# A first feed-forward net with seven block products for eight, a down pass of its own, and weight sums on GpSimd

## The diff under test

The first net becomes `up_first` and `down_first`. The token half of z and the weights are taken as 2 x 2 blocks: the inner pair i (its g and its v block) and the two halves of the model width for the weights (A11, A12, A21, A22), the halves of the width and of the tokens (640 each) for z. Pairs 0 and 1 (HEAD = 2) are made as before; for pairs 2 to 21 seven products of the blocks and of their sums (S1 to S4, T1 to T4) stand for eight. Each of the seven is made twice, for 320 tokens of each half (p = 0, 1), with four blocks of width and three matmuls. The sums of z and the sums of weight quarters are made by GpSimd; VectorE splits the weights and forms the four results out of PSUM. V goes to DRAM for all 22 pairs, and a down pass of 132 chunks (44 for each of the token pieces of 512, 512 and 256) reads it back, accumulates over all 22 blocks in PSUM, and loads the down weights once for each piece. The column sums for layer 1 move into the down pass. The attention becomes a block of its own (`middle`), behind a barrier, with its first loads and norm pieces made in the down pass. The diff is cut to the core:

```diff
 def front(nc, m):
-    norm2, norm1 = Pieces(nc, m, "n01", 0, 1, TOK, m.ztmp_p), Pieces(nc, m, "n10", 1, 0, TOK, m.ztmp_t)
-    att = attention(nc, m, norm1)
-    up = ffn(nc, m, 0, TOK, norm2, norm1, att)
+    first_places(nc, m)
+    m.landed = [m.sem(f"landed{k}") for k in range(KD)]
+    m.norm1 = Pieces(nc, m, "n10", 1, 0, TOK, m.ztmp_t, sem=m.kept_sem)
+    m.start = attention_start(nc, m)
+    norm2 = SummedPieces(nc, m, "n01", 0, 1, TOK, None)
+    down = down_first(nc, m, m.norm1, m.start)
+    up = up_first(nc, m, norm2, down)
     pr = rg_out(nc, m, norm2, up)
     rg = rglru(nc, m, pr)
-    pr.prev, up.prev, att.prev, att.bias_made = rg, pr, up, rg.bias_made
-    in_turn(nc, [rg, pr, up, att])
+    pr.prev, up.prev, down.prev, m.start.prev = rg, pr, up, down
+    in_turn(nc, [rg, pr, up, down])
+def middle(nc, m):
+    in_turn(nc, [attention(nc, m, m.norm1, m.start)])
...
-def ffn(nc, m, l, ntok, norm, tail, nxt):
...
+class FirstSlots:
+    PAGES = (2, 0, 1, 3, 6, 4, 7, 5, 8)
+    MADE = (A11, A22, S1, S2, A12, S3, S4)
+    USED = (A11, S2, A12, S3, S1, S4, A22)
+    def __init__(self):
+        free = [(page, None) for page in self.PAGES]
+        self.page, self.freed_by = {}, {}
+        for i in range(HEAD, KF):
+            for x in self.MADE:
+                self.page[i, x], self.freed_by[i, x] = free.pop(0)
+            for x in self.USED:
+                free.append((self.page[i, x], (i, x)))
+        self.left = dict(free)
...
+def up_first(nc, m, norm, nxt):
...
+    SETS = ((4, 5, 6), (7, 0, 1))
+    HEAD_BANK = (0, 1, 2, 3, 4, 5, 6, 7, 0, 1, 2, 3)
...
+    def slot_free(eng, key):
+        page, by = slots.page[key], slots.freed_by[key]
+        if by is not None:
+            eng.wait_ge(prod_done, number(by[0], 1, by[1]))
+        elif page in RAW_LOW:
+            eng.wait_ge(w_low, RAW_LOW[page])
+        else:
+            eng.wait_ge(first_done, PAGE_DONE[page])
...
+    def bank(i, p, x):
+        a, b, c = SETS[p]
+        return {A11: a, A12: a, S4: a, S2: b, S3: b, A22: b, S1: c}[x]
...
+        def snap(i, p):
+            act.wait_ge(prod_done, number(i, p, A11))
+            if (i, p) != ROUNDS[0]:
+                act.wait_ge(formed, FORMED.index((*ROUNDS[ROUNDS.index((i, p)) - 1], "c21")) + 1)
+            nc.scalar.activation(m.f_snap[:, :], out_of(i, p, A11), ACT.Copy).then_inc(snapped, 1)
+        def c11(i, p):
+            act.wait_ge(prod_done, number(i, p, A12))
+            act.wait_ge(g_conv, i)
+            nc.scalar.activation(m.f_U[0][:, COLS * p:COLS * p + COLS], out_of(i, p, A12), ACT.Copy).then_inc(c11_done, 1)
+        def mid_v(i):
+            if i < HEAD:
+                act.wait_ge(evac, (6, 12)[i])
+            else:
+                act.wait_ge(formed, FORMED.index((i, 1, "c21")) + 1)
+            if i > 0:
+                act.wait_ge(v_out, 16 * i)
+            nc.scalar.activation(m.f_V[:, :], m.f_U[1][:, :], ACT.Identity, scale=fw(1, i, "v"), bias=fw(3, i, "v")).then_inc(v_mid, 1)
+        def mid_g(i):
+            if i < HEAD:
+                act.wait_ge(evac, (3, 9)[i])
+            else:
+                act.wait_ge(formed, FORMED.index((i, 1, "c12")) + 1)
+                act.wait_ge(c11_done, 2 * (i - HEAD) + 2)
+            if i > 0:
+                act.wait_ge(v_ready, i)
+            nc.scalar.activation(m.f_G[:, :], m.f_U[0][:, :], ACT.Identity, scale=fw(1, i, "g"), bias=fw(3, i, "g")).then_inc(g_mid, 1)
...
+        for i in range(HEAD, KF):
+            if i > HEAD:
+                mid_v(i - 1)
+                snap(i, 0)
+                silu(i - 1)
+            else:
+                snap(i, 0)
+                copy_out(11)
+                mid_v(1)
+                for k in range(4):
+                    t4_high(k)
+            if i + 1 < KF:
+                split_high(act, i + 1, A11)
+            else:
+                nxt.early_scalar(act, 0)
+            c11(i, 0)
+            if i + 1 < KF:
+                split_high(act, i + 1, A22)
+            snap(i, 1)
+            if i + 1 < KF:
+                split_high(act, i + 1, S1)
+            c11(i, 1)
+            if i + 1 < KF:
+                for x in (S2, A12, S3, S4):
+                    split_high(act, i + 1, x)
+            else:
+                nxt.early_scalar(act, 1)
+            mid_g(i)
+    def gpsimd(gp):
+        def sum_of(i, x):
+            in0, in1, op = {S1: (raw(i, "A21"), raw(i, A22), ALU.add), S2: (slot(m.f_S, i, S1), raw(i, A11), ALU.subtract),
+                            S4: (raw(i, A12), slot(m.f_S, i, S2), ALU.subtract), S3: (raw(i, A11), raw(i, "A21"), ALU.subtract)}[x]
+            if x == S1:
+                landed(gp, i, "A21")
+                landed(gp, i, A22)
+            elif x == S2:
+                landed(gp, i, A11)
+            elif x == S4:
+                landed(gp, i, A12)
+            if (i, x) != SUMS[0]:
+                gp.wait_ge(summed, SUMS.index((i, x)))
+            slot_free(gp, (i, x))
+            nc.gpsimd.tensor_tensor(slot(m.f_S, i, x), in0, in1, op).then_inc(summed, 1)
+        for k in range(4):
+            gp.wait_ge(norm.shifted, 2 * KD + k + 1)
+            nc.gpsimd.tensor_tensor(m.f_T1S[:, k, :], Z("12", k), Z("11", k), ALU.subtract).then_inc(t_sum, 1)
+        for k in range(4):
+            gp.wait_ge(norm.shifted, 2 * KD + 4 + k + 1)
+            gp.wait_ge(norm.low, KD + k + 1)
+            gp.wait_ge(t_sum, k + 1)
+            nc.gpsimd.tensor_tensor(Z("11", k), Z("22", k), m.f_T1S[:, k, :], ALU.subtract).then_inc(t_sum, 1)
+            gp.wait_ge(norm.low, KD + 4 + k + 1)
+            gp.wait_ge(t_sum, 5 + 2 * k)
+            nc.gpsimd.tensor_tensor(Z("21", k), Z("21", k), Z("11", k), ALU.subtract).then_inc(t_sum, 1)
+        for i, x in SUMS:
+            sum_of(i, x)
...
+        def bank_free(i, p, x):
+            r = ROUNDS.index((i, p))
+            if x == A11:
+                if r < 2:
+                    pe.wait_ge(evac, (5, 8)[r])
+                else:
+                    pe.wait_ge(formed, FORMED.index((*ROUNDS[r - 2], "c12")) + 1)
+            elif x == A12:
+                pe.wait_ge(snapped, r + 1)
+            elif x == S4:
+                pe.wait_ge(c11_done, r + 1)
+            elif x == S2:
+                if r < 2:
+                    pe.wait_ge(evac, (6, 9)[r])
+                else:
+                    pe.wait_ge(formed, FORMED.index((*ROUNDS[r - 2], "c21")) + 1)
+            elif x == S1:
+                if r < 2:
+                    pe.wait_ge(evac, (7, 10)[r])
+                else:
+                    pe.wait_ge(formed, FORMED.index((*ROUNDS[r - 2], "c22")) + 1)
+            else:
+                pe.wait_ge(formed, FORMED.index((i, p, {S3: "s16", A22: "u3"}[x])) + 1)
+        def product_of(i, p, x):
+            pe.wait_ge(w_low, SPLITS.index((i, x)) + 1)
+            bank_free(i, p, x)
+            if (i, p) == ROUNDS[0] and x in (S1, S2, S3, A22):
+                pe.wait_ge(t_low, {S1: 4, S2: 8, S3: 12, A22: 16}[x])
+            wH, wL = slot(m.f_H, i, x), slot(m.f_L, i, x)
+            fresh = x in (A11, S2, S1, S4)
+            for k in range(4):
+                zH, zL = moving(x, k, p)
+                w = slice(k * P, (k + 1) * P)
+                for n, (wt, z) in enumerate(((wH, zH), (wH, zL), (wL, zH))):
+                    ins = nc.tensor.matmul(out_of(i, p, x), wt[:, w], z, start=(fresh and k == 0 and n == 0), stop=(k == 3 and n == 2), skip_group_check=True)
+            ins.then_inc(prod_done, 1)
...
+        def low(i, x):
+            dve.wait_ge(w_high, SPLITS.index((i, x)) + 1)
+            dve.wait_ge(summed, SUMS.index((i, {A11: S3, A22: S1, S1: S2, S2: S4, A12: S4, S3: S3, S4: S4}[x])) + 1)
+            nc.vector.tensor_tensor(slot(m.f_L, i, x), slot(m.f_S, i, x), slot(m.f_H, i, x).bitcast(F32), ALU.subtract).then_inc(w_low, 1)
+        def form(i, p, name, kind, h, in0, x):
+            at = HALFT * h + COLS * p
+            dst = m.f_U[kind][:, at:at + COLS]
+            dve.wait_ge(prod_done, number(i, p, x))
+            nc.vector.tensor_tensor(dst, dst if in0 is None else in0, out_of(i, p, x), ALU.add).then_inc(formed, 1)
+        def behind(i, p, name):
+            dve.wait_ge(formed, FORMED.index((i, p, name)) + 1)
+        def s16(i, p):
+            dve.wait_ge(snapped, ROUNDS.index((i, p)) + 1)
+            form(i, p, "s16", 0, 1, m.f_snap[:, :], S2)
+        def u3(i, p):
+            form(i, p, "u3", 1, 1, m.f_snap[:, :], S3)
+        def x12(i, p):
+            behind(i, p, "s16")
+            form(i, p, "x12", 0, 1, None, S1)
+        def c22(i, p):
+            behind(i, p, "u3")
+            form(i, p, "c22", 1, 1, None, S1)
+        def c12(i, p):
+            behind(i, p, "x12")
+            form(i, p, "c12", 0, 1, None, S4)
+        def c21(i, p):
+            form(i, p, "c21", 1, 0, m.f_snap[:, :], A22)
+        order = Order(dve, taps_order)
+        def taps_g(i):
+            dve.wait_ge(g_mid, i + 1)
```

(217 more changed lines are left out.)

1255 lines of the change are left out of this document (657 added, 598 removed).

## The computation

```python
def conv_ffn(z, w_up, conv_w, conv_b, w_down):
    u = dwconv(z @ w_up, conv_w, conv_b, FFN_CONV // 2)
    g, v = jnp.split(u, 2, axis=-1)
    return (jax.nn.silu(g) * v) @ w_down
...
        xl = xl + mods[2] * yl
        zl = modulate(rmsnorm(xl, norm2_g[l]), mods[3], mods[4])
        xl = xl + mods[5] * conv_ffn(zl, ffn_w_up[l], ffn_conv_w[l], ffn_conv_b[l], ffn_w_down[l])
        if need_ctx:
            ...
            xc = xc + cmods[5] * conv_ffn(zc, ffn_w_up[l], ffn_conv_w[l], ffn_conv_b[l], ffn_w_down[l])
```

## The kernel as it stood

| | us |
|---|---|
| median of three runs | 2883.98 (2881.82 to 2887.42) |
| profiled execution, its own time | 2880.96 |
| its span | 2879.2 |
| TensorE busy | 2831.8 |
| VectorE busy | 1696.1 |
| ScalarE busy | 1137.8 |
| GpSimd busy | 619.4 |
| VectorE busy from 590 to 1530 us, the stretch of the first net | 600.62 of 940.00 |
| GpSimd busy in that stretch | 47.43 |
| a gate (V by G, 1280 columns) on VectorE | 1.492 |
| a copy of 1280 columns on ScalarE (hH from V) | 1.278 |
| a 512-column split on VectorE while GpSimd made a sum, in the second net | 1.46 |
| that sum on GpSimd | 2.04 |

### Profiler output for the unedited kernel

How to read it: one execution, slowest core, us unless ns; L and a number is a source line. 1 busy time by engine, 2 the same in 40 slices (tenths; PEclk the granted TensorE clock), 3 DMA queues, 4 the chain that set the end, 5 groups by cost and what they waited for, 6 DMA issues and landing times. The chain is left out here.

```text
span 2879.2 us, 39269 instructions
## 1 busy us (share of the span) xinstructions
PE 2831.8 (98%) x15789; PEld 2371.7 (82%) x15789; DVE 1696.1 (59%) x2364; ACT 1137.8 (40%) x1500; POOL 619.4 (22%) x483
## 2 busy tenths in 40 slices
PE   8999999999999999999999999999999999999999
PEld 6888887878888888888887888888787788887888
DVE  7677666276766656665656045545638888885111
ACT  6676874141122121112224244444525444444331
POOL 3322230200000000000014344433424000005653
PEclk9999999999999999999999999999999999999999
DMA  9544434112122222222103443333433222227442
GB/s 341 148 116 113 119 86 169 55 52 66 55 63 66 74 81 66 81 74 74 52 30 98 143 122 93 85 92 82 123 126 103 81 88 85 76 69 261 156 139 72
DMA packets 300084, 293.31 MB, mean 102 GB/s; under 512 B 43763, under 2 KB 260178, under 8 KB 297856
## 3 DMA queue, kind: packets, MB, share of 16 engines
q1 hardware_dynamic: 284576, 236.45, 27.0%
q0 software_dynamic: 15296, 54.35, 6.1%
q10 hardware_dynamic: 32, 0.01, 0.0%
HBM read 241.29 MB, written 46.47 MB: 100 GB/s over the span
## 5 line engine op out<-in xcount | busy, mean ns | idle before, releaser
L758 PE MATMUL ps<-zH,wH 128*128 128x512 f32 (+1 forms) x1392 | 494.4, 355 | 2.0 <-DVEq L2552 2.0
L758 PE MATMUL ps<-zL,wH 128*128 128x512 f32 (+1 forms) x1392 | 492.9, 354 | 0.0
L758 PE MATMUL ps<-zH,wL 128*128 128x512 f32 (+1 forms) x1392 | 492.5, 354 | 0.0
L758 PEld LDWEIGHTS ps<-zH,wH 128*128 128x128 f32 x1392 | 263.2, 189 | 47.1 <-issue 7.8
L758 PEld LDWEIGHTS ps<-zL,wH 128*128 128x128 f32 x1392 | 263.3, 189 | 36.4
L758 PEld LDWEIGHTS ps<-zH,wL 128*128 128x128 f32 x1392 | 263.1, 189 | 36.6
L4157 POOL TENSOR_TENSOR slotL<-slotS,slotH 128x512 fp32r<-128x512 f32 x88 | 125.0, 1429 | 451.4 <-ACT slotH L4087 451.4
L2571 DVE SCALAR_TENSOR_TENSOR res<-ps,mod,res 128x1024 f32<-128x1024 f32 (+1 forms) x160 | 134.1, 880 | 102.1 <-PE ps L758 94.7
L2212 POOL DMA_DIRECT2D modw<-in_mod_w_dram x24 | 21.3, 886 | 764.7 <-DVE acc L2662 764.7
L2972 POOL TENSOR_SCALAR S<-S,rowstat 128x608 f32<-128x608 f32 (+1 forms) x63 | 136.0, 2158 | 199.3 <-DVE rowstat L3267 199.3
L3179 ACT ACTIVATE S<-S,rowstat 128x640 f32<-128x640 f32 (+1 forms) x128 | 103.5, 809 | 144.2 <-DVE rowstat L3262 144.2
(11 more groups left out here) (452 smaller groups left out, 6822.2 us busy)
## 6 DMA issues: line engine op xcount, KB each, us to landing
modw<-in_mod_w_dram POOLq DMA_DIRECT2D x40, 1024.0 KB, 5.8
wraw<-in_ffn_w_up_dram SPq DMA_DIRECT2D x77, 512.0 KB, 4.0
slotS<-in_ffn_w_down_dram SPq DMA_DIRECT2D x88, 256.0 KB, 2.8
wraw<-in_na_w_in_dram SPq DMA_DIRECT2D x32, 512.0 KB, 4.1
bias<-scratch_bias SPq DMA_DIRECT2D x512, 32.0 KB, 1.8
wraw<-in_ffn_w_down_dram SPq DMA_DIRECT2D x22, 512.0 KB, 3.4
scratch_h<-V SPq DMA_DIRECT2D x22, 512.0 KB, 2.6
scratch_xT<-res SPq DMA_DIRECT2D x16, 512.0 KB, 5.5
```

Of the source, the lines that this page charges most:

```text
L758: last = nc.tensor.matmul(ps[:, slot * SLOT + c:slot * SLOT + c + n], w(k), r(k)[:, c:c + n], start=(k == 0 and i == 0), stop=(k == K - 1 ...
```

## A guess before measuring

TensorE was taken to bound the kernel where the change acts. Matmul saving, waits, and start and down-pass costs summed as -61 + 39 + 10 = -12 us, giving 2872 us, range 2832 to 2914.

## Measured

Run time went up by 4.6%.

The changed kernel takes 3017.26 us (median of four runs, 3014.76 to 3019.21) against 2882.9 us before (four runs): 1.0463 times the time before, 95% interval 1.0445 to 1.0481. It is 134 us slower; the forecast was 12 us faster, with a range that ended at 2914 us. The profiled execution took 3014.76 us, its span is 3012.8 us.

The account below looks back on a forecast made before the run.

Parts of the forecast that it names:

- The step that failed: Down pass: it keeps its matmuls and their column counts, so it gains nothing.
- "a few" us: New barrier and the down pass's 256-column chunks: they cost a few us more, size not given separately.
- the saving: Up products, pairs 2 to 21: matmuls fall from 549 us to 488 us, 61 us less.
- the way it is lost in the up products: Up products: late splits and formings before c21 make TensorE wait 1.4 to 2.5 us per pair, 28 to 50 us over twenty.
- The strongest other way: Up products: GpSimd and VectorE contention costs 4 us a pair, 80 us, ending at 2913 us; slower by over 0.2%: 0.34.

## Afterwards

### Why the prediction was wrong

**The main cause: the column sums of layer 1's modulation, moved into the down pass, where VectorE shares its way to SBUF, the memory that the engines work in, with GpSimd's weight splits.** Before, the 32 sums lay over 765 us of the old net, GpSimd was busy for 46 of 933 us, and every one of the 224 operations took 483 to 487 ns. After, they lie over 293 us in which GpSimd splits the down weights, and take 700 and 794 ns on average, 3782 ns at the longest: the 74 that ran beside a GpSimd operation took 1279 ns on average, the other 150 483 to 489 ns. TensorE's program has a transpose of each pair of sums between the down products, so it stood 73 us, up to 13.5 us at a time. With seven of the eight operations of each sum left out, and nothing else changed, the kernel took 2941.5 us instead of 3017.3: 76 us of the 134. With all sums made and only GpSimd's splits of the down weights left out (ScalarE wrote a copy in their place), the operations took 503 and 534 ns, the waits for them fell to 33.6 us, and the kernel took 2959.3 us (one execution): 58 us. So most of the price is the meeting of the two engines. The rest is not that the sums are too many for VectorE: in that run, where two sums fell into three chunks, the transposes waited only once, 1.7 us, in 56 us. Of the 33.6 us, 15.0 came after VectorE had stood 12.93 us for the reload of the residual, and 15.2 where it waited for the next token piece of the gated values from DRAM and split it, each time with a sum behind it in its program. With seven of the eight operations of each sum left out, three waits of 15.7 us in all stayed at these same places.

That it is the way to memory, and not the engine, shows in what was spared: VectorE's 240 formings in the up products, of which one input lies in PSUM, took 473 to 491 ns; 20 of them ran beside a GpSimd operation, and these took 487 to 491 ns. The 140 splits there, with both inputs in SBUF, took 1248 ns on average where they met GpSimd (39 of them) and 676 to 693 ns where they didn't.

The Trainium skill, SBUF — State Buffer, section "SBUF: two separate sides", says that a VectorE operation with two SBUF inputs and a GpSimd operation that reads SBUF take one port pair by an exclusive lock, for a whole instruction, and the other fully blocks. The trace agrees in which operations are held up. By that rule one of 0.48 us that finds GpSimd at work would last up to some 1.8 us, with the 1.3 us of a GpSimd operation ahead of it (an estimate from the page's rule and the trace's durations). The mean of 1279 ns lies within that, but the longest, 3782 ns, met two GpSimd operations in a row, 1272 and 1265 ns, and lasted 0.8 us longer than these two and its own 0.485 us together, which one lock for one instruction does not give.

**The step that failed.** The prediction took the down pass to keep its matmuls and so to gain nothing, and put "a few" us on its 256-column chunks and the new barrier together. The matmuls were indeed the same, 302 us at their pace. The pass lasted 435 us, 133 us more. The prediction costed VectorE and GpSimd with care in the up products and never made the same list for the down pass, although the change moves 224 VectorE operations into it. The list would have shown that nothing was to spare: a sum takes 0.35 + 3.61 us undisturbed, two belong to each of the first eight steps, and a step is three chunks of 12 x 0.227 = 2.7 us. That is 7.9 us of sums in 8.2 us, before the adds, the splits of the gated values and GpSimd's blocking. Undisturbed, the sums just fitted, as the run without GpSimd's splits showed; there was no room for an operation that GpSimd held up or for a wait of VectorE for a load.

**The clock.** The waits cost more than their length. TensorE's granted clock, 1.00 over the net before, was 0.70 and 0.68 on average in the two stretches with the longest waits, between its levels of 1.2 and 2.4 GHz:

```profile
1280.00:1306.00 26.00, 10.23 (x41) 8.25 (x41) 15.53 (x23) 4.19 (x7) 10.18 (x9) 0.70 0.40 140
1420.00:1437.00 17.00, 3.46 (x17) 2.53 (x15) 16.50 (x24) 6.59 (x12) 6.51 (x6) 0.68 0.58 196
```

Over the down pass it was 0.90, and 0.97 without the sums. The 435 us are 302 us of matmuls, some 88 us of waits (the sums' 73, the rest at the pass's start, its norm and its splits), and 45 us in which matmuls ran late, at the lower clock and behind the waits; that last part is a remainder, not a measurement.

**What was right: the saving and the way it is lost in the up products.** Seven products for eight were forecast to save 61 us of matmul, at 0.145 us for 320 columns; measured 0.146, 57 us. Waits of 28 to 50 us were forecast over the twenty pairs, from one chain: the split of A11 waits for GpSimd's S3, seven splits and five formings then stand before c21, and mid_v, the snapshot and taps_g come after. Measured 58 us: 50 in the twenty pairs' repeated waits, for the snapshot, for s16 and before A22, and one of 6.5 and one of 1.4 us besides. The timeline of one pair of the changed kernel shows that chain:

```profile
967.48 1.30 POOL L3174 TENSOR_TENSOR f_slotS<-f_slotS,f_raw21b 128x512 f32<-128x512 f32 x1 [2.20 <-PE ps L3227]
...
968.88 2.40 DVE L3290 TENSOR_TENSOR f_slotL<-f_slotS,f_slotH 128x512 fp32r<-128x512 f32 x2 [4.47 <-POOL f_slotS L3174]
969.26 1.46 POOL L3174 TENSOR_TENSOR f_slotS<-f_slotS,f_slotS 128x512 f32<-128x512 f32 x1 [0.49 <-PE ps L3227]
...
975.80 0.48 DVE L3297 TENSOR_TENSOR f_Uv<-f_snap,ps 128x320 f32<-128x320 f32 x1
976.68 1.44 ACT L3077 ACTIVATE f_V<-f_Uv,vec 128x1280 f32<-128x1280 f32 x1
976.80 3.27 DVE L789 SCALAR_TENSOR_TENSOR f_G<-f_Ug,vec,f_G 128x1023 f32<-128x1023 f32 x4 [0.53 <-ACT f_G L3087]
978.02 0.41 ACT L3063 ACTIVATE f_snap<-ps 128x320 f32<-128x320 f32 x1
...
978.58 0.39 PE L3227 MATMUL ps<-zH,f_slotH 128*128 128x320 f32 x1 [1.25 <-ACT f_snap L3063]
...
980.29 0.49 DVE L3297 TENSOR_TENSOR f_Ug<-f_snap,ps 128x320 f32<-128x320 f32 x1 [0.21 <-DVE f_G L789]
...
980.92 0.39 PE L3227 MATMUL ps<-zH,f_slotH 128*128 128x320 f32 x1 [0.35 <-DVE f_Ug L3297]
```

VectorE stands 4.47 us until S3 is made (967.48), the two splits take 2.40 us beside the next sum instead of some 1.3, and c21 comes at 975.80. With the sums on VectorE instead of GpSimd the kernel took 2997.4 us, 20 us less: the part of the change that gives them to GpSimd costs time by itself. With the snapshot put before mid_v it took 3018.5 us: that link of the chain costs nothing, because s16 behind taps_g is late as well, and TensorE waits for the later of the two. The up products lasted 568 us, 76 us above their 492 us of matmul; the waits account for 58, and the other 18 were not measured by themselves. So the up products alone, at 568 us against some 549 us for the same products by the paces of the kernel before (an estimate), already lost what they had saved.

**The strongest other way.** The prediction's strongest way to a slower kernel was contention of GpSimd and VectorE, at 4 us a pair in the up products and 2913 us. It named the contention rightly and looked for it in one place only. Moving GpSimd's sums there to VectorE gave 20 us, 1 us a pair; in the down pass, leaving out GpSimd's splits gave 58 us.

**What stays open.** With the sums left out, the weight sums on VectorE and the snapshot first, the kernel still took 2924.1 us, 41 us more than before. Its up products of 551 us and its down pass of 366 us stand 59 and 64 us over their matmuls. Cutting the sums' loads to a quarter as well, with the sums left out, gave 4 us, so it is not these loads. The reload of the residual, for which VectorE stood 9.86 us in the changed kernel, and the read of the gated values stand before the waits that stayed without GpSimd's splits and without most of the sums, but no run took them away, so their price is open. Another place for the transposes was not tried either.

### What to carry to other kernels

When a change moves work to another stage, make the list of every engine for the stage that receives it, by the durations of the trace and in the time that the stage has, even if its matmuls are the same. Two engines that share a way to memory can't be costed by their sums of busy time: an operation of VectorE with its inputs in SBUF pays the rest of GpSimd's instruction, one that reads PSUM did not here. And work for TensorE that depends on a side job belongs far behind that job in its program, since one late transpose holds up all products behind it and the clock with them. The same goes for VectorE: a side job behind a wait for a load is late by that wait.

### What the runs showed of the hardware

- VectorE's operations with two SBUF inputs of 256 columns went from 485 ns to 1279 ns on average and as much as 3782 ns beside GpSimd; the first operation of a sum, with one SBUF input, from 346 ns to as much as 1639 ns. Formings of 320 columns with one input in PSUM took 487 to 491 ns beside GpSimd, and 473 to 490 ns otherwise.
- In place of GpSimd's splits, copies on ScalarE took 632 ns each (median), and VectorE's sums fell to 503 and 534 ns on average. Those that still ran long met GpSimd's adds for the norm, which stayed.
- A matmul of 320 columns in a stream with a weight load each started every 0.146 us, on the line between 256 columns (0.118 us) and 512 (0.227 us).
- In the stretches around TensorE's waits of 12.35 and 13.54 us the mean granted clock was 0.70 and 0.68.
